# Entry of the second block: the norm's shift as an operation with two scalars, the upper tiles scaled once, both residual halves in a row

### What is the reference?

```python
# end of the first block
ffn = routed_experts(h, ...)                       # 32 experts, top 4
x = layer_norm(DEEPNORM_ALPHA * h + ffn, ln2_g, ln2_b)
# start of the second block
hn = rms_norm(x, norm1_g)
z  = hn @ w_in                                     # columns: r, k, v, low-rank parts, q, k, v, gates
```

### What was edited?

Three things, all at the entry of the second block. The shift is made by `tensor_scalar` (one tensor, a scalar per partition, a constant) in the place of `scalar_tensor_tensor` (two tensors and a constant). The upper tiles are scaled once, to `raw_T`, and a copy of four tiles in one instruction makes `raw_hi` from it. VectorE makes both residual halves ahead of the rests of the upper tiles, not one before them and one after them.

```diff
 # ScalarE
                 for k in range(4, KD):
-                    for to in (raw_T, raw_hi):
-                        ins = act.activation(to[:, k, t * P:(t + 1) * P], bank[4 + 2 * t + 1][:, (k % 4) * P:(k % 4 + 1) * P], ACT.Identity,
-                                             scale=hat_scale[:, k:k + 1], bias=hat_shift[:, k:k + 1])
-                ins.then_inc(x_upper, 1)
+                    ins = act.activation(raw_T[:, k, t * P:(t + 1) * P], bank[4 + 2 * t + 1][:, (k % 4) * P:(k % 4 + 1) * P], ACT.Identity,
+                                         scale=hat_scale[:, k:k + 1], bias=hat_shift[:, k:k + 1])
+                ins.then_inc(split_ready, 1)
+
+            def raw_second_upper(t):
+
+                act.wait_ge(split_ready, 8 + t + 1)
+                act.copy(raw_hi[:, 4:KD, t * P:(t + 1) * P], raw_T[:, 4:KD, t * P:(t + 1) * P]).then_inc(x_upper, 1)
...
             for t in range(TT):
                 raw_second(t)
+            for t in range(TT):
+                raw_second_upper(t)
             root(0)
 # VectorE
                 link(dve.reciprocal(rstd[:, t:t + 1], rstd[:, t:t + 1]))
-                dve.scalar_tensor_tensor(out=n_mean[:, t:t + 1], in0=mv[:, t, 0:1], scalar=-1.0, in1=rstd[:, t:t + 1],
-                                         op0=ALU.mult, op1=ALU.mult).then_inc(top_ready, 1)
+                dve.tensor_scalar(n_mean[:, t:t + 1], mv[:, t, 0:1], rstd[:, t:t + 1], -1.0, ALU.mult, ALU.mult).then_inc(top_ready, 1)
...
             dve.wait_ge(split_ready, 4 + 4)
-            first_residual(0)
+            for t in range(TT):
+                first_residual(t)
             for t in range(TT):
                 raw_rest(1, t)
-            first_residual(1)
             rest_half("r", (0,))
...
-            dve.wait_ge(split_ready, 4 + 4 + 1)
+            dve.wait_ge(split_ready, 4 + 4 + 2 + 1)
```

### Where does the old version spend its time?

The page is one execution under the profiler, slowest core; times in us unless marked ns, Lnnn a source line. Parts: engine busy times, 40 slices in busy tenths (PEclk is TensorE's granted clock), DMA queues, the critical chain, the costliest instruction groups (busy, mean ns, idle before and its releaser), DMA issues.

```text
span 1490.1 us, 23587 instructions
## 1 busy us (share of the span) xinstructions
PE 1396.8 (94%) x10106; PEld 783.5 (53%) x10106; DVE 519.2 (35%) x931; ACT 343.9 (23%) x512; POOL 89.4 (6%) x44
## 2 busy tenths in 40 slices
PE   7989999999999999899989989997999999999998
PEld 6543333333333333333333333333979989799998
DVE  1763121111211211111111111114889658655666
ACT  0531011010100110000000001003665543435442
POOL 0000000000000000000000000002000050123232
PEclk9999999999999999999999999998999999999999
DMA  9699999999999999999999999996544214255552
GB/s 360 241 390 370 428 428 427 429 428 429 429 428 428 427 428 429 429 429 426 428 428 427 428 429 428 429 429 272 179 142 167 107 41 157 85 180 186 183 197 84
DMA packets 45125, 491.38 MB, mean 330 GB/s; under 512 B 5008, under 2 KB 5520, under 8 KB 13488
## 3 DMA queue, kind: packets, MB, share of 16 engines
q1 hardware_dynamic: 44928, 490.48, 80.2%
q10 hardware_dynamic: 144, 0.13, 0.0%
HBM read 489.54 MB, written 1.05 MB: 329 GB/s over the span
## 4 chain that ended last, share of the span: by engine, by line
PE 64%; DMA 28%; DVE 4%; ACT 3%; issue 1%; SPq 0%; DVEq 0%; ACTq 0%
DMA ring<-in_w_exp 20%; PE bank L816 16%; PE bank L845 10%; PE bank L870 7%; PE bank L871 7%; PE bank L872 7%; DMA work<-in_w_exp 5%; DMA spare<-in_w_exp 3%; PE bank L774 3%; PE bank L762 2%; PE bank L711 2%; PE bank L632 1%; PE bank L662 1%; PE bank L782 1%; ACT spare L1432 1%; PE bank L836 1%
## 5 line engine op out<-in xcount | busy, mean ns | idle before, releaser
L816 PE MATMUL bank<-ring,spare 128*64 128x512 f32 x1344 | 304.7, 600 | 24.9 <-DMA ring<-in_w_exp 24.8
L1940 DVE TENSOR_SCALAR work<-bank 128x512 f32<-128x512 f32 x32 | 22.1, 692 | 743.9 <-PE bank L816 743.9
L816 PEld LDWEIGHTS bank<-ring,spare 128*64 128x64 f32 x1344 | 93.6, 138 | 222.9 <-issue 162.7
L872 PE MATMUL bank<-work_parts,ring_parts 128*128 128x256 f32 x592 | 166.2, 281 | 0.0
L845 PE MATMUL bank<-ring,spare 128*64 128x512 f32 x672 | 148.8, 596 | 14.7 <-ACT spare L1432 14.7
L870 PE MATMUL bank<-work_parts,ring_parts 128*128 128x256 f32 x568 | 159.4, 281 | 2.3 <-DVE work_parts L2429 2.3
L871 PE MATMUL bank<-work_parts,ring_parts 128*128 128x256 f32 x568 | 159.7, 281 | 0.0
L1428 ACT ACTIVATE work<-work 128x512 f32<-128x512 f32 x32 | 20.2, 631 | 538.7 <-DVE work L1940 538.7
L816 PE MATMUL bank<-work,spare 128*64 128x512 f32 x576 | 129.7, 595 | 8.3 <-DMA work<-in_w_exp 8.3
L872 PEld LDWEIGHTS bank<-work_parts,ring_parts 128*128 128x128 f32 x592 | 112.9, 191 | 0.0
L870 PEld LDWEIGHTS bank<-work_parts,ring_parts 128*128 128x128 f32 x568 | 108.8, 192 | 3.6 <-issue 2.4
(11 more groups left out here) (449 smaller groups left out, 1745.9 us busy)
## 6 DMA issues: line engine op xcount, KB each, us to landing
ring<-in_w_exp SPq DMA_DIRECT2D x126, 2048.0 KB, 34.6
work<-in_w_exp SPq DMA_DIRECT2D x54, 2048.0 KB, 34.6
spare<-in_w_exp SPq DMA_DIRECT2D x12, 2048.0 KB, 31.3
ring<-in_ffn_up SPq DMA_DIRECT2D x22, 1024.0 KB, 4.9
ring<-in_ffn_down SPq DMA_DIRECT2D x22, 512.0 KB, 3.4
ring<-in_w_in SPq DMA_DIRECT2D x2, 2048.0 KB, 17.0
ring<-in_w_out SPq DMA_DIRECT2D x4, 1024.0 KB, 16.7
ring<-in_w_k SPq DMA_DIRECT2D x4, 1024.0 KB, 5.7
```

The lines of the kernel that those rows point to most:

```text
L816: ins = pe.matmul(to[n2 * CAP:(n2 + 1) * CAP, :], x_e[:, 2 * j + kk, :], w[:, b, kk, n2 * BANK:(n2 + 1) * BANK], start=False, stop=j == UP ...
L872: return pe.matmul(to, left[1], right[0], start=False, stop=stop, skip_group_check=True)
L1940: dve.tensor_scalar(gt, bank[4][:, :], LIMIT, None, ALU.min).then_inc(gt_ready, 1)
```

### How fast was the old version?

| what | us |
|---|---|
| median of 3 runs (lowest to highest) | 1491.76 (1490.67 to 1491.99) |
| the profiled execution | 1491.91 |
| its span | 1490.1 |
| busy in the span: TensorE, VectorE, ScalarE, GpSimd | 1396.8, 519.2, 343.9, 89.4 |
| last expert's matmuls end, entry of the second block begins | 1029.45 |
| first matmul of "lora" (L870) | 1040.64 |
| 72 matmuls of "lora" end | 1051.38 |
| one residual half: multiply L2009, add L2010 | 1.22, 1.23 |
| 16 activations of L1473 (8 per tile), one every | 0.35 |
| granted clock of TensorE: to 1034.6, then to 1044.9, then | 1.00, 0.50, 1.00 |

### What did the forecast say?

A serial chain (shift, second tile's normalizing, transposes, scaling, splitting, then TensorE without a gap) bounds the kernel; 2.0 us from the shifts plus the 0.32 us wait, about 2.3 us, gives 1489.4 us, 1487.9 to 1491.3 in 8 of 10 cases.

### Did it help?

New time over old: 0.9981, so close to no change.

| what | before | after |
|---|---|---|
| median of 19 runs, us (lowest to highest) | 1490.67 (1488.08 to 1493.0) | 1488.2 (1484.81 to 1489.8) |
| ratio, with its 95% interval | 1 | 0.9981 (0.9975 to 0.9988) |
| the profiled execution, us | 1491.91 | 1485.09 |
| its span, us | 1490.1 | 1483.3 |

By the ratio the kernel became faster by 0.19%, which is 2.8 us (1.8 to 3.7) of 1490.67; the two medians lie 2.5 us apart. The two profiled executions lie 6.8 us apart, far more than that, so the first thing to do is to see how much of the 6.8 us belongs to the change.

A forecast was written before the change was run, and what follows sets the result against it.

The forecast's parts named there:

- Two waits of 0.67 and 1.34 us: Second block's entry: the shifts stop waiting for GpSimd, giving back 0.67 and 1.34 us, so "lora" starts 2.0 us earlier.
- the 0.32 us wait for the RMS factor: Behind "lora": TensorE's 0.32 us wait for the RMS factor is removed by the earlier roots.
- the sum: Whole kernel: 2.0 us from the shifts and the 0.32 us wait, about 2.3 us lasting to the end, 1489.4 us.
- would come just in time: In "lora": upper rests end near 1044.5 instead of 1046.08 us; TensorE wants them near 1044.7 us.
- TensorE sets the pace behind it: Behind the RMS factor: TensorE sets the pace, so about 2.3 us should last to the kernel's end.
- most likely within 0.2%: Whole kernel's time: a change of no more than 0.2% either way, given 0.69.
- the faster side: Whole kernel's time: faster by over 0.2%, given 0.25.
- The strongest way to the other side: Entry: GpSimd holds up the new shift, upper rests come late by over 0.32 us; near 1492.5 us; slower side 0.06.

### Why was the prediction right in its mechanism and off in its call?

The main cause of the outcome is the form of the shift, the operation of VectorE that writes -mean/std, one element per partition, for each of the two tiles. The old one reads two tensors and stood until the GpSimd instruction in flight had ended (0.88 and 1.55 us, each ending within 0.02 us of it). The new one reads one tensor and a scalar per partition and does not wait (0.21 us twice, in the middle of GpSimd's instructions). With the new shift alone the second block's first projection ("lora") started 1.99 us earlier, counted from the end of the experts' matmuls, and the kernel took 0.9982 (0.9973 to 0.9991) of its time before, not to be told from the whole change's 0.9981 (0.9975 to 0.9988). With the old shift put back into the whole change, the projection started where it had (11.16 us after the experts, 11.19 before), and the ratio was 0.9997 (0.9988 to 1.0006). With the old shift kept and GpSimd's work cut into short instructions, the same operation took 0.17 and 0.19 us and the kernel 0.9984 of its time. So it is neither the shape nor the operation that is slow, but the neighbour.

Point by point:

- *Two waits of 0.67 and 1.34 us go, and the projection starts 2.0 us earlier.* Measured 0.67, 1.34 and 1.99 us. This held because every link behind the second shift hangs on it in series: normalizing, transposes, scaling, splitting.
- *The other two parts (the upper tiles scaled once, the residual halves in a row) are beside the chain and end the 0.32 us wait for the RMS factor.* The wait is gone with the whole change, but the term was mis-sized: the 0.32 us were taken for fixed, and the granted clock of TensorE, which the sum put at nothing, moved them. With the new shift alone the wait was 0.76 us, as the 72 matmuls of the projection before it took 0.43 us less than in the kernel before. With the whole change they took 0.69 us more than that and filled most of the wait. On top of the new shift the two parts won 0.22 us at the RMS factor (2.20 against 1.98) and 0.11 us at the second norm's factor (2.09 against 1.98). With the old shift they won 0.70 and 0.37 us, so time won beside the chain was not lost at once; in the time of the kernel, 0.9997 (0.9988 to 1.0006), it can't be told from nothing.
- *The rests of the upper tiles (the second parts of their split) would come just in time, near 15.05 us after the experts.* They ended at 15.06 us, and TensorE did not wait.
- *TensorE sets the pace behind it, so 2.3 us last.* At the sum over heads, 72 us after the experts, the lead was 2.30 us, and 2.09 us at the second norm's factor, 264 us after them. That the first meets the sum so closely is in part luck: the removed wait and the clock, which pull in opposite directions, each moved the lead by some tenths. What of it lasts to the end can only be read from the many runs, 2.8 us (1.8 to 3.7).
- *1489.4 us, most likely within 0.2%.* This is the step that failed: the last one, from a lead to a call. The sum's own fall, from 1491.76 to 1489.4 us, is 0.16%, and it was put under "within 0.2%" with 0.69, as if a gain that lasts would pass for none. The runs showed 0.19%, just within that line, but with an interval (0.12% to 0.25%) that lies clear of zero: the change is a real gain, and the faster side had too little weight at 0.25. The time itself was off by its starting point: the 2.3 us were taken from 1491.76 us, the median of three runs, while 19 runs put the kernel before at 1490.67 us (1488.08 to 1493.0); 1.1 of the 1.2 us by which the median of 1488.2 us lies under the forecast are that.
- *The strongest way to the other side, that the new shift is held up as well,* did not come about. The trace before held a sign of it that was not used: of the two operations of the new form from which the 0.21 us were taken, the first ran wholly inside a subtraction of GpSimd and was not held up.

```profile
1287.87 3.51 POOL L2525 TENSOR_TENSOR ring_parts<-ring,ring_parts 128x1024 fp32r<-128x1024 f32 x1 [63.49 <-ACT ring_parts L1682]
...
1291.11 0.21 DVE L2415 TENSOR_SCALAR work<-work 128x1 f32<-128x1 f32 x1 [0.81 <-ACT work L1692]
```

The Trainium skill, SBUF — State Buffer, "SBUF: two separate sides", says that VectorE and GpSimd share a pair of ports as an exclusive lock: of a GpSimd instruction and a VectorE operation that has two SBUF inputs (against a GpSimd instruction that reads SBUF) or runs in a two-port mode, whichever starts first has the pair for its whole instruction while the other is fully blocked. The trace agrees in the wait: the old shifts ended 0.01 to 0.02 us after the GpSimd instruction that had started before them, however long that one still had to run. The ports themselves are not to be seen in a trace.

### What carries over to other kernels?

When a tiny operation takes several times its usual length, it pays to look for what ends at the same instant: here GpSimd's whole instruction ended within 0.02 us of the old shift, four times out of four. Where GpSimd works beside a serial chain, an operation of VectorE on that chain with one element per partition can be tried with one tensor and a scalar per partition, or GpSimd's work cut short while the chain runs; either started the first projection 2.0 us earlier here. A gain of 2 us is measured from an event just ahead of the change: the profiles of the five kernels, which are the same up to the end of the experts, were already up to 3.2 us apart there.

### What did the runs show of the hardware that was not expected?

TensorE's clock rose at another point of the first projection in every trace. The windows around the rise (stretch, its length, busy us and instructions of TensorE, its weight loads, VectorE, ScalarE and GpSimd, granted clock, share and GB/s of the DMA), with the whole change:

```profile
1039.50:1040.00 0.50, 0.50 (x4) 0.50 (x4) 0.50 (x1) 0.47 (x2) 0.00 (x0) 0.50 0.00 0
1040.00:1040.50 0.50, 0.50 (x5) 0.50 (x5) 0.50 (x2) 0.50 (x1) 0.00 (x0) 0.66 0.00 0
1040.50:1041.00 0.50, 0.50 (x6) 0.50 (x6) 0.50 (x2) 0.50 (x1) 0.00 (x0) 1.00 0.00 0
```

With the new shift alone:

```profile
1040.50:1041.00 0.50, 0.50 (x4) 0.50 (x4) 0.35 (x1) 0.50 (x3) 0.00 (x0) 0.50 0.00 0
1041.00:1041.50 0.50, 0.50 (x5) 0.50 (x5) 0.00 (x0) 0.50 (x2) 0.00 (x0) 0.71 0.00 0
1041.50:1042.00 0.50, 0.50 (x6) 0.50 (x6) 0.00 (x0) 0.50 (x3) 0.00 (x0) 1.00 0.00 0
```

The share of full speed in the middle window puts the rise at about 1040.3 us and 1041.3 us: 4.9 us after the start of the projection in the one, 3.3 us in the other. The same reading of the half-microsecond windows around the fall and the rise in all five traces, in us from the first matmul of the projection:

| kernel | the clock fell to 1.2 GHz | rose to 2.4 GHz | 72 matmuls, first start to last |
|---|---|---|---|
| new shift alone | -7.0 | 3.3 | 10.03 |
| whole change, old shift put back | -6.4 | 3.8 | 10.26 |
| before | -6.0 | 4.2 | 10.46 |
| whole change | -5.4 | 4.9 | 10.72 |
| old shift, GpSimd's work in pieces | -4.1 | 6.1 | 11.28 |

The later the rise, the longer the same matmuls took. The stretch at 1.2 GHz was equally long in these five places (that in the feed-forward part was shorter, about 3.4 us), and the rise came late where the fall had come late. The fall lies among the transposes ahead of the projection or in the gaps around them, after TensorE had been idle for most of the time since the experts. What sets the points of fall and rise was not tried. With the whole change the 72 matmuls took 0.69 us longer than with the shift alone. That is why the whole change leads by 0.22 us at the RMS factor, and not by the 0.76 us of the wait that it takes away.

A wait behind GpSimd is also to be seen for an operation of VectorE with one tensor, where the operands are longer. In the timeline of the kernel before, near its end:

```profile
1475.97 2.38 POOL L2525 TENSOR_TENSOR ring_parts<-ring,ring_parts 128x1024 fp32r<-128x1024 f32 x1 [5.37 <-ACT ring_parts L1682]
...
1476.70 1.80 DVE L2463 CAST work_parts<-work 128x256 fp32r<-128x256 f32 x1
```

This rounding of 256 columns ends 0.15 us after GpSimd's subtraction (1478.35 us) and takes 1.80 us. Of the other 21 of its line in that trace, the nine that started while a subtraction of GpSimd ran took 0.41 us and ended 0.16 us after it, and the twelve that met none took 0.29 or 0.30 us. So one tensor alone is no safeguard; the new shift, with one element per partition, was not held up in any of its four occurrences, and what would happen to a longer one of its form was not tried.
